# Squares and high parts on ScalarE, and a norm applied to the up projection's results, in a two-block transformer on one core

### Which function is being tuned?

```python
# block one, layer l          (x 2)
hn = modulate(rms_norm(h, norm_g[l, 0]), sh1, sc1)      # norm "f1"
h = h + 0.5 * g1 * swiglu(hn, ffn1_w_in[l], ffn1_w_out[l])
hn = modulate(rms_norm(h, norm_g[l, 1]), sh2, sc2)      # norm "z"
z = hn @ w_in[l]                                        # four mixers, joined in `mixed`
h = h + g2 * (mixed @ w_out[l])                         # phase "o"
hn = modulate(rms_norm(h, norm_g[l, 2]), sh3, sc3)      # norm "f2"
h = h + 0.5 * g3 * swiglu(hn, ffn2_w_in[l], ffn2_w_out[l])
# block two, layer l          (x 2)
z2 = rmsnorm(h, norm_mix[l]) @ w_in_2[l]                # norm "z2"; three attentions, gates
h = h + merged @ w_o[l]                                 # phase "wo"
h = h + square(relu(rmsnorm(h, norm_mlp[l]) @ w_up[l])) @ w_down[l]   # norm "up", phases "up", "dn"
out = rmsnorm(h, norm_final)                            # norm "final"
# rmsnorm(x, g) = x * rsqrt(mean(x * x) + 1e-6) * g
```

### What does the change do?

- The squares move to ScalarE: `take_squares` writes square 0 into PSUM (`norm_rstd`) and the others into two buffers of `square`. VectorE only adds them (`add_squares`), two at a time and one group later, with the running sum in PSUM. The squares of k-tiles 6 and 7 aren't added: `norm_sum` has three products of ones, for the sum of 0 to 5, for 6 and for 7. The memsets of `no_squares` go.
- In a phase's first product TensorE waits for the high part of k, does the four matmuls that need only that for both halves of the columns, then waits for the low part and does the other two.
- The Ln/Exp table is loaded ahead of the squares: in `ffn` after the last gate, in block two after the sigmoids. In block two's `dn` phase and norm `z2` of layer 1 and `final` none is loaded.
- Ahead of `f1` of layer 1, `z` and `z2`, `squares_and_norm` rounds chunk 0 and the first half of chunk 1, then squares 6 and 7, and then rounds the second half of chunk 1 (in `z` and `z2`) ahead of the norm, or (in `f1`) behind the norm's k-tile 4.
- Norm `up` leaves the inputs. `weigh_up` on ScalarE multiplies `h[k]` by the gain alone and rounds it while phase `wo` still runs. The product of chunk 0 runs at once, `norm_sum` stands behind it, Exp is taken with scale -1.0 (the square of the reciprocal root), and VectorE multiplies each of the 16 results in PSUM by it, ahead of the multiplication with the relu.

```diff
-        square, square_sum = sb("square", S), sb("square_sum", S)
+        square, square_sum = sb("square", 2, S), sb("square_sum", S)
...
+                        for k in range(n if first else 0):
+                            kx, kw = k_tiles(phase, i)[0] + k0 + k, half * 4 + k
+                            pe.wait_ge(scalar_done, eng.at(f"hi {first} {kx}"))
+                            for c in range(2):
+                                ws = cols(c)[0]
+                                mm(outs[c], w_hi[:, q, kw, ws], hn[:, kx], start=kx == 0 and c == 0, stop=False)
+                                mm(outs[c], w_lo[:, q, kw, ws], hn[:, kx], start=False, stop=False)
+                            pe.wait_ge(vector_done, eng.at(f"split {first} {kx}"))
+                            for c in range(2):
+                                last = mm(outs[c], w_hi[:, q, kw, cols(c)[0]], hn_lo[:, kx],
+                                          start=False, stop=kx == KT - 1 and c == 1)
...
             def norm_sum(n):
-                pe.wait_ge(vector_done, eng.at(f"seven {n}"))
+                pe.wait_ge(vector_done, eng.at(f"added {n} 5"))
                 mm(norm_total, ones, square_sum[:], start=True, stop=False)
-                pe.wait_ge(vector_done, eng.at(f"h {n}"))
-                mm(norm_total, ones, square[:], start=False, stop=True) \
-                    .then_inc(tensor_done, eng.step(f"sum {n}"))
+                for k in (6, 7):
+                    pe.wait_ge(scalar_done, eng.at(f"square {n} {k}"))
+                    last = mm(norm_total, ones, square[:, k % 2], start=False, stop=(k == 7))
+                last.then_inc(tensor_done, eng.step(f"sum {n}"))
...
-                norm_sum("up")
                 for i in range(16):
                     b = bank[:, i % 4].rearrange("p (c s) -> p c s", c=2)
                     product("up", (i,), (b[:, 0], b[:, 1]), first=None if i else "up",
-                            free=((parts_done, f"up split {i - 4}"),) if i >= 4 else ())
+                            free=((parts_done, f"up split {i - 4}"),) if i >= 4
+                            else () if i else ((vector_done, "h up 4"),))
+                    if i == 0:
+                        norm_sum("up")
...
+            def squares_and_norm(n, phase, shift=None):
+                round_chunk(phase, 0)
+                act.wait_ge(weights_in[slot_of(phase, 1)], eng.arrived(phase, 1))
+                round_half(phase, 1, 0)
+                take_squares(n, (6, 7))
+                if phase[0] == "z":
+                    round_half(phase, 1, 1)
+                    norm(n, phase, shift)
+                else:
+                    norm(n, phase, shift, late=((4, 1),))
...
+                functions(ln_exp)
                 for i in range(2, 16):
                     round_chunk(s + "out", i)
+                    if i in (5, 9, 13):
+                        take_squares(following, (i // 2 - 2, i // 2 - 1))
...
+            def add_squares(n, g):
+                for k in (2 * g, 2 * g + 1):
+                    dve.wait_ge(vector_done, eng.at())
+                    dve.wait_ge(scalar_done, eng.at(f"square {n} {k}"))
+                    if k:
+                        tt(norm_rstd if k < 5 else square_sum[:], square[:, k % 2], norm_rstd, ALU.add) \
+                            .then_inc(vector_done, eng.step(f"added {n} {k}"))
...
                 for i in range(16):
                     dve.wait_ge(relu_done, eng.at(f"up relu {i}"))
+                    if i == 0:
+                        dve.wait_ge(scalar_done, eng.at("rstd up"))
+                    both = bank[:, i % 4].rearrange("p (c s) -> p c s", c=2)
+                    tt(both, both, rstd_2, ALU.mult).then_inc(vector_done, eng.step())
+                    dve.wait_ge(vector_done, eng.at())
                     tt(bank[:, i % 4], act_tmp[:, i % 2], bank[:, i % 4], ALU.mult) \
                         .then_inc(vector_done, eng.step(f"up squared {i}"))
```

More of the change, by code:

```diff
@@ L1059, in z2_unit @@
                             free=(freed_by(before),) if before >= 0 and 0 in part else (),
[L1060 removed]
+                            first=f"z2 {layer}" if p == 0 else None)
                 def rotate(n):
@@ L1190, in norm_root, with weigh_up, norm @@
                 act.wait_ge(scalar_done, eng.at())
-                f(norm_rstd, rstd[:], ACT.Exp, scale=-0.5).then_inc(scalar_done, eng.step(f"rstd {n}"))
-            def norm(n, shift=None, begun=False):
+                f(dst, rstd[:], ACT.Exp, scale=scale).then_inc(scalar_done, eng.step(f"rstd {n}"))
+            def weigh_up(ks, gain_at):
+                for k in ks:
+                    act.wait_ge(vector_done, eng.at(f"h up {k}"))
+                    if k >= 2:
+                        act.wait_ge(vector_done, eng.at(f"split up {k - 2}"))
+                    gain = norm2[:, gain_at + k:gain_at + k + 1]
+                    f(normed[:, k % 2], h[:, k], ACT.Identity, scale=gain).then_inc(scalar_done, eng.step())
+                    f(hn[:, k, :], h[:, k], ACT.Identity, scale=gain).then_inc(scalar_done, eng.step(f"hi up {k}"))
+            def norm(n, phase, shift=None, begun=False, late=()):
                 if not begun:
                     norm_root(n)
-                if n == "final":
-                    return
                 for k in range(KT):
@@ L1305, in _ @@
                 if layer:
-                    ahead[0] = 0
-                    round_to("f1in", 1)
-                norm("f1", 0, begun=not layer)
-                ffn("f1")
-                ahead[0] = 0
-                round_to("z", 1)
-                norm("z", 24)
+                    squares_and_norm("f1", "f1in", 0)
+                else:
+                    norm("f1", "f1in", 0, begun=True, late=((4, 0), (7, 1)))
+                ffn("f1", "z")
+                squares_and_norm("z", "z", 24)
+                ahead[0] = 2
                 round_to("z", 4)
@@ L1445, in _ @@
                         f(g, g, ACT.Sigmoid).then_inc(scalar_done, eng.step(f"gate {i}" if br == 2 else None))
-                ahead[0] = 0
-                round_to("up", 1)
-                norm("up")
+                functions(ln_exp)
+                for i in range(4):
+                    if i < 3:
+                        take_squares("up", (2 * i, 2 * i + 1))
+                    weigh_up((2 * i, 2 * i + 1), 16 + 8 * layer)
+                    if i < 2:
+                        round_chunk("up", i)
+                take_squares("up", (6, 7))
+                norm_root("up", rstd[:], -1.0)
                 for i in range(16):
@@ L1463, in _ @@
                     round_chunk("dn", i)
-            norm("final")
+                    if i in (5, 9, 13):
+                        take_squares(AFTER_DN[layer], (i // 2 - 2, i // 2 - 1))
+            take_squares("final", (6, 7))
+            norm_root("final")
             for t in range(2):
@@ L1734, in _ @@
                 scale_norm("f1", lambda k: col(der, k), 0)
-                ffn("f1", 16, layer)
-                eng.alias("seven z", f"one{layer}", "f1 added 7")
-                eng.alias("h z", f"one{layer}", "f1 squares 7")
+                ffn("f1", 16, layer, "z")
                 dve.wait_ge(vector_done, eng.at())
```

120 lines of the change are left out of this document (56 added, 64 removed).

### What does the profiler show before the change?

One profiled execution on the slowest core, in us unless ns is written; L12 is line 12 of the kernel. 1 busy time (PEld: TensorE's weight loads), 2 busy tenths in 40 slices (PEclk: granted clock), 3 DMA queues, 4 the chain that ended last, 5 costly groups with the idle time before them and its releaser, 6 DMA issues.

```text
span 2143.1 us, 36458 instructions
## 1 busy us (share of the span) xinstructions
PE 2042.3 (95%) x15438; PEld 1957.5 (91%) x15438; DVE 931.0 (43%) x1761; ACT 917.3 (43%) x1393; POOL 1333.1 (62%) x612
## 2 busy tenths in 40 slices
PE   6999997999989999889999999999999999999998
PEld 3999896899989998779998999988999999988998
DVE  3554766552455377754124432144233432134223
ACT  2444454344444335434444345524534445524543
POOL 1778660477967786316786764505896764505885
PEclk8999998999989999999999999999999999999999
DMA  9997550786579785217554543335554543335552
GB/s 321 359 329 255 180 177 20 235 289 195 182 269 346 250 259 168 88 59 255 180 168 152 188 141 118 119 120 175 180 195 137 190 145 117 121 118 173 181 197 79
DMA packets 356787, 398.18 MB, mean 186 GB/s; under 512 B 8984, under 2 KB 318992, under 8 KB 356624
## 3 DMA queue, kind: packets, MB, share of 16 engines
q1 hardware_dynamic: 356464, 395.65, 56.4%
q10 hardware_dynamic: 160, 0.20, 0.0%
HBM read 394.77 MB, written 1.05 MB: 185 GB/s over the span
## 4 chain that ended last, share of the span: by engine, by line
PE 90%; DVE 4%; ACT 3%; SPq 1%; issue 1%; DMA 1%; DVEq 0%; ACTq 0%
PE bank L705 73%; PE bank L782 5%; PE bank L1103 3%; PE bank L804 1%; PE bank L933 1%; PE bank L899 1%; DVE arena L1636 1%; PE bank L1067 1%; SPq L533 1%; ACT arena L1265 1%; PE bank L696 1%; PE bank L994 1%; DVE arena L1680 1%; DMA arena<-in_ada_w 1%; ACT w_hi L1164 1%
## 5 line engine op out<-in xcount | busy, mean ns | idle before, releaser
L671 POOL TENSOR_TENSOR w_lo<-ring,w_hi 128x1024 fp32r<-128x1024 f32 (+2 forms) x608 | 1332.9, 2219 | 790.1 <-ACT w_hi L1164 789.5
L705 PE MATMUL bank<-hn,w_hi 128*128 128x256 f32 x2912 | 848.8, 291 | 26.4 <-DVE hn_lo L1573 15.8
L705 PE MATMUL bank<-hn_lo,w_hi 128*128 128x256 f32 x2912 | 833.1, 286 | 0.0
L705 PE MATMUL bank<-hn,w_lo 128*128 128x256 f32 x2912 | 832.5, 286 | 0.0
L1164 ACT ACTIVATE w_hi<-ring 128x1024 fp32r<-128x1024 f32 (+2 forms) x608 | 576.4, 975 | 486.8 <-PE bank L705 356.8
L705 PEld LDWEIGHTS bank<-hn,w_hi 128*128 128x128 f32 x2912 | 568.2, 195 | 37.1 <-issue 34.9
L705 PEld LDWEIGHTS bank<-hn_lo,w_hi 128*128 128x128 f32 x2912 | 568.4, 195 | 4.5 <-issue 3.8
L705 PEld LDWEIGHTS bank<-hn,w_lo 128*128 128x128 f32 x2912 | 568.0, 195 | 0.0
L705 PE MATMUL bank<-gated,w_hi 128*128 128x256 f32 x1408 | 249.7, 280 | 0.0
L705 PEld LDWEIGHTS bank<-gated,w_hi 128*128 128x128 f32 x1408 | 215.0, 187 | 0.0
L705 PE MATMUL bank<-gated,w_lo 128*128 128x256 f32 x704 | 196.4, 279 | 0.0
(11 more groups left out here) (188 smaller groups left out, 2101.0 us busy)
## 6 DMA issues: line engine op xcount, KB each, us to landing
ring<-in_ffn_w_in SPq DMA_DIRECT2D x88, 1024.0 KB, 6.2
ring<-in_w_in SPq DMA_DIRECT2D x72, 1024.0 KB, 5.1
arena<-in_ada_w SPq DMA_DIRECT2D x35, 2048.0 KB, 10.4
ring<-in_w_up SPq DMA_DIRECT2D x32, 1024.0 KB, 5.5
ring<-in_w_down SPq DMA_DIRECT2D x32, 1024.0 KB, 5.1
ring<-in_ffn_w_out SPq DMA_DIRECT2D x32, 768.0 KB, 4.5
ring<-in_ffn_w_out SPq DMA_DIRECT2D x32, 640.0 KB, 4.1
ring<-in_w_in SPq DMA_DIRECT2D x16, 512.0 KB, 3.7
```

Source lines behind the costliest of these rows:

```text
L671: pool.tensor_tensor(w_lo[:, q, ks], ring[:, r, k0:k0 + n], w_hi[:, q, ks], ALU.subtract) \
L705: last = mm(out, a, b, start=start and i == 0, stop=stop and i == 2)
```

### How long did it take before?

| | us |
|---|---|
| median of 3 runs | 2144.16 (2143.16 to 2144.63) |
| the profiled execution | 2144.87 |
| its span | 2143.1 |
| TensorE busy | 2042.3 |
| VectorE busy | 931.0 |
| ScalarE busy | 917.3 |
| GpSimd busy | 1333.1 |

### What was expected?

TensorE, busy 95% of the span, was taken to bound the kernel, so only its waits at norms could give time. Terms of 10.0 + 6.4 + 5.6 + 4.4 + 1.1 + 1.2 + 0.3 = 29.0 us gave 2115; 8-in-10 range 2108 to 2122.

### What happened to the run time?

Change in run time: -1.4%.

The changed kernel takes 2113.46 us (median of 4 runs, 2112.9 to 2116.12), the kernel before in the same comparison 2143.66 (4 runs, 2143.13 to 2144.63): a ratio of 0.9861, 95% interval 0.9844 to 0.9878. That is 30.2 us less. The profiled execution has a span of 2111.6 us against 2143.1, 31.5 less, and a mean granted clock of 0.986 against 0.971.

What follows compares the result with a forecast made beforehand.

Steps and rivals of the forecast that it cites:

- first norm: Very first norm: TensorE starts 0.5 us earlier at half clock, worth 0.3 us.
- Up: Phase up, both layers: the gap behind wo goes, clock returns, ones products cost 1.31 us per layer; 10.0 us gained.
- the cover at chunk 2: Phase up: chunk 2 is split only 0.4 us before TensorE needs it; 0.3 us taken off for both layers.
- Norm f1 of layer 1: TensorE starts 6.5 us earlier, less 0.6 for a rounding, plus 0.5 for clock: 6.4 us, between 5.5 and 7.3.
- Norm z: Both layers: start 2.6 us earlier, clock 0.6, small operations against it; 2.8 us each, 5.6 in all.
- small operations' term: At z, VectorE's small operations now run beside GpSimd's subtractions, so scaling may start up to 0.7 us late; 0.4 taken.
- Norm z2: Layer 0: start 3.4 us earlier plus 1.0 for clock, 4.4; layer 1: 0.9 plus 0.2, 1.1 us.
- f2, final: Norm f2, both layers: start 0.51 us earlier plus 0.1 for clock, 1.2 us together; final norm: nothing.
- (a): Rival at the norms and up: the clock gives nothing back, only earlier starts gain, 21.4 us, so 2122.8; chance 0.09.
- (b): Rival at the norms: the clock never falls and small operations cost nothing; 33.8 us gained, 2110.4; chance 0.09.
- (c): Rival in out phases: squares block rounding at 18 places; 2.0 us each gives 2151; chance 0.05, including other gain-taking stalls.
- (d): Rival at up: it does not start at once, weighing stands behind roundings; gives 2 us, not 10: 2123; chance 0.05.

Runs made afterwards that it cites:

- e5_mult_twice: Changed kernel with the new multiplication of up's results done twice in each of 32 chunks; 2114.16 us.
- e4_round_early: Changed kernel with ScalarE rounding chunk 2's halves behind high parts 4 and 6 in the norms before z and z2, not behind all eight; 2111.53 us.
- e11_best: Changed kernel with chunk 2 rounded within norms z and z2, extra ones products at norms and ahead of the very first product, small operations left in place; 2109.13 us.
- e8_all_warm: Changed kernel with chunk 2 rounded within norms z and z2, z's small operations behind the norm, six extra ones products per norm (not up, final); 2108.09 us.
- e2_wait_low: Changed kernel with first products waiting for each k-tile's low part before all six matmuls again; 2118.19 us.
- e10_table_at_norm: Changed kernel with the Ln/Exp table load back at each norm, right ahead of its Ln; 2120.22 us.
- e7_squares_5x: Changed kernel with ScalarE's squares of k-tiles 0 to 5 taken five times in the three ffn out phases and down; 2113.88 us.
- e6_small_round: Changed kernel with chunk 2 rounded within norms z and z2, and VectorE's seven small operations at z placed behind the norm; 2113.75 us.
- e12_sum_six: Changed kernel with k-tile 6's square added to the sum by VectorE, TensorE's first ones product waiting for that sum; 2117.70 us.

### Why was the prediction right?

**Direction and size** were right: 2113.46 against 2115, within the likeliest case's own range. By the stretches the change gave 28.0 where 28.7 stood in the sum without the first norm.

**Up** was right step by step. No gap at either layer; 1.29 us of products of ones (1.31); 183.91 us from wo's end to dn's end (182.7 + 1.3). I had taken 0.3 off for the cover at chunk 2; TensorE never waited there, and the gain was 10.7 and not 10.0 (the other 0.4 is 0.2 per layer by which the two sums were low). The multiplication was 0.70 and free, which e5_mult_twice shows with a second one.

**Norm f1 of layer 1**: the start was right, 3.9 us behind the last matmul (3.7). TensorE's start came 6.3 earlier (6.5). The mis-sized terms stand behind it: I took 0.5 of at most 1.2 for the clock, and the rows show 1.00 throughout, so all of it; and the rounding, for which I took 0.6 off, made the high part of k 5 only 0.4 late and the eight k-tiles 0.1 longer than the 7.1 without it. 7.6 instead of 6.4.

**Norm z**: the start was right (252.21 + 2.23 = 254.44 in the time of before, forecast 254.4 and up to 0.4 late). The step that failed is what follows it: "Clock: 0 to 1.2, I take 0.6". I asked what TensorE could regain in the first product, and not what stands behind that product. With the norm ended earlier, the rounding of chunk 2, which ScalarE reaches only behind its eighth high part, and GpSimd's split of it are last. TensorE waited 0.8 and 1.2 us for them; before, behind its slower product, it waited for neither. So 2.6 us at each start became 2.2. e4_round_early shows it by taking it away: 1.2 and 1.7 us. The small operations' term was right in kind, 0.3 late at layer 0, and e11_best prices it at 0.23 where I took 0.4.

**Norm z2** has the same step missing. The start in layer 0 was 1164.7 in the time of before (forecast 1164.6) and in layer 1 1651.1 (1651.0), yet they gave 0.4 and 0.75 less than forecast. e8_all_warm, with the rounding moved and the clock kept, returns 1.0 in each. The load at 1648.01 in the earlier trace rows asks for a set that is already in place, while the Trainium skill's drain is for a switch to a different one; the 1.4 us more that it would have meant did not come.

**f2, final**: 0.53 and 0.54 against 0.6, and nothing at final. e2_wait_low gives back 0.51 and 0.53, so it is the order of the matmuls, as argued.

**First norm**: 2.2 came and 0.3 was forecast, but this is no finding. In the profiles of the other kernels, whose start is the same code but for e2_wait_low, e10_table_at_norm and e11_best, the first long piece begins between 83.71 and 86.60 us; the kernel before had 86.61. The start holds the waits for the first DMAs, and one profile of each can't show a gain of 0.3 there.

**Rivals.** (a), the clock gives nothing back, fell with the clock rows of f1, z2 and up at 1.00. (b), it never falls and small operations are free, fell with z of layer 0 (0.50) and f2 (0.59 over 400 to 404). (c) fell with e7_squares_5x, (d) with up's rows.

I also took it for granted that a stretch which the change doesn't touch takes as long as before. Here that was wrong by 1.2 us in the mixers, and by up to 3.6 in other runs. Those 1.2 us and the 2.2 of the start are in the 31.5 us between the two spans by luck: no part of the change is known to give them.

### What carries over to other kernels?

When a wait gets shorter, follow each engine's order one piece past the place where the waiting engine starts again: what hid behind the old wait (here the rounding and splitting of the next chunk) is last next. A norm that scales each column alike can go into a product's results, and TensorE then needn't stand at all; but with squares on an idle engine, the table loaded ahead and the high parts first, the ordinary form comes within 3.4 us a layer of it. For edits worth a few us compare stretches between the same two points of the traces, and read the clock of the stretches that nothing touched before believing a median.

### What did the runs show of the hardware?

Untouched code varies with the granted clock. The two mixers stretches took 83.5 to 87.6 us over the profiles; in e6_small_round, where the clock was 0.59 early in phase o, 12 matmuls ran in 4 us instead of 20, and the 128 of the phase took 30.8 us where the changed kernel has 29.3.

In a product paced by other engines the fallen clock costs little. At z it was 0.50 in layer 0 (254 to 256) and 1.00 in layer 1 (804 to 806), and both gained 2.2 us; keeping it up was worth 0.4 at each f2 and at most 0.8 elsewhere, though single matmuls took 0.21 instead of 0.12.

VectorE's operations with both inputs in SBUF wait beside GpSimd, however small they are. The one of 4 elements per partition at z took 0.15 us before, with GpSimd idle; now it takes 1.20 and ends at 250.46, where GpSimd's subtraction ends at 250.44. One of 8 elements took 2.00 us at f1 in e12_sum_six. The additions with one input in PSUM took 0.43 us at most, and a ScalarE square of 256 took 0.40 to 0.42 at all 70 places. The page "SBUF — State Buffer" of the Trainium skill, section "SBUF: two separate sides", has a lock, held for a whole instruction, between a GpSimd operation and a VectorE operation with two SBUF inputs, and these rows agree with it.
